# Decoder step: index scores of the sample group with pages as weights, its keys in rows of 512 columns, and another order of loads and taps

## What was changed

- Index scores: each transposed index page is the weight of a matmul whose moving operand is the eight index queries, so that the scores come out with keys on the partitions; one relu for all sequences, a multiplication by the head weights and a reduction on VectorE, and four transposes take the place of the relu per sequence and of the one-hot matmuls.
- Keys: four pages of a sequence are transposed into one tile, and the queries are multiplied with rows of 512 columns. The logits of the new token are computed between the key pages, in a row, and transposed once.
- Values: five buffers in place of four, a fifth group of pages loaded among the keys.
- VectorE does the sample group's scores and top-k right after the prompt's masks. Of its 124 taps 36 stay in the sample stage; in attention there is one per pair in blocks 0 to 4 and two in blocks 5 to 7.
- The prompt values are loaded when the keys have been used, the bias when the sample's probabilities have been transposed, ahead of the last three groups of value pages.

The diff, cut to its core (buffers and their places are left out, but for the values'):

```diff
@@ -217,7 +217,7 @@
...
-TAPS_SAMPLE, TAPS_IN = (32, 24, 20), (0, 0, 1, 1, 1, 1, 1, 1)
+TAPS_SAMPLE, TAPS_IN = (6, 30), (1, 1, 1, 1, 1, 2, 2, 2)
@@ -466,7 +472,10 @@
...
-    vpg += [rw.again(4096).take("s_v_pages2", [P, NPG, DA]), rh.again(kis_at).take("s_v_pages3", [P, NPG, DA])]
+    vpg += [rw.again(4096).take("s_v_pages2", [P, NPG, DA]), rh.again(kis_at).take("s_v_pages3", [P, NPG, DA]),
+            rxz.again(lg_at).take("s_v_pages4", [P, NPG, DA])]
+    vals = r.take("s_values", [64, DA])
+    assert kis_at + 8 * S <= CT * 4 * T
 
@@ -672,7 +681,7 @@
@@ -681,31 +690,30 @@
...
+            if b == 4:
+                sp.wait_ge(masked, 1)
+                sp.wait_ge(si_c, 1)
             for q in range(NPG):
-                sp.dma_start(vpg[b % 4][:, q, :], A["cache_v"][0, bass.ds(page(NPG * b + q), 1)].rearrange("a p h d -> p (a h d)")).then_inc(v4_in[b % 4], 16)
-
-        for r in range(2):
-            sp.wait_ge(kv_out[r], 64)
+                sp.dma_start(vpg[b % 5][:, q, :], A["cache_v"][0, bass.ds(page(NPG * b + q), 1)].rearrange("a p h d -> p (a h d)")).then_inc((v4_in + pages_in)[b], 16)
+
         for i in range(DB * NPG):
             if i >= 4:
                 sp.wait_ge(sk_t, i - 3)
             sp.dma_start(kpg[i % 4][:, :], A["cache_k"][0, bass.ds(page(i), 1)].rearrange("a p h d -> p (a h d)")).then_inc(k_in[i % 4], 16)
-            if i == 3 * NPG - 1:
-                sp.wait_ge(si_t, DB)
             if i == 4 * NPG - 1:
-                sp.wait_ge(si_w, DB)
-            if i % NPG == NPG - 1 and i // NPG < 4:
+                sp.wait_ge(si_w, 1)
+            if i % NPG == NPG - 1 and i // NPG < 5:
                 v_pages(i // NPG)
-        for b in range(4, DB):
-            sp.wait_ge(sv_t, b - 3)
-            v_pages(b)
-
-        sp.wait_ge(s_att, 1)
+        for r in range(2):
+            sp.wait_ge(kv_out[r], 64)
+        sp.wait_ge(sk_s, DB * NPG)
+        sp.dma_start(v_[:, :, :], o["v_prompt"][0, 0].rearrange("(t p) h d -> p t (h d)", p=P)).then_inc(v_in, 16)
+        sp.wait_ge(sp_t, 1)
         toeplitz = bass.AP(toep_d.tensor, P - 1, [[NH * 384 - 1, P], [384, NH], [1, 2 * P]])
         sp.dma_start(bt[:, :, :], toeplitz).then_inc(bt_in, 16)
-        for r in range(2):
-            sp.wait_ge(kv_out[r], 64)
-        sp.dma_start(v_[:, :, :], o["v_prompt"][0, 0].rearrange("(t p) h d -> p t (h d)", p=P)).then_inc(v_in, 16)
+        for b in range(5, DB):
+            sp.wait_ge(sv_t, b - 4)
+            v_pages(b)
@@ -1092,31 +1097,36 @@
...
-        act.activation(rself[:, :], ps[0:NH, 4, 0:DB], ACT.Relu, scale=DH ** -0.5).then_inc(si_r, 1)
-        for b in range(DB + 1):
-            if b == 4:
+        act.wait_ge(si_t, 1)
+        act.activation(rself[:, :], ps[0:NH, 3, 64:64 + DB], ACT.Relu, scale=DH ** -0.5).then_inc(si_r, 1)
+        for b in range(DB):
+            act.wait_ge(si_t, b + 1)
+            if b >= 2:
+                act.wait_ge(si_s, b)
+            act.activation(kis[b % 2][:, :], ps[0:DH, b % 2, :], ACT.Copy).then_inc(si_c, 1)
+            if b == 3:
                 act.wait_ge(in_c, 3 * NIN)
                 act.wait_ge(qbd_z, 1)
                 for m in range(CT):
                     for e in range(2):
                         ins = act.activation(qbd[64 * e:64 * e + 64, m, 2 * m + e:DB * 64:64 + NH], qx[64 * e:64 * e + 64, m, S:T], ACT.Copy)
                 ins.then_inc(qbd_ok, 1)
-            if b < DB:
-                act.wait_ge(si_t, b + 1)
-                if b >= 2:
-                    act.wait_ge(si_s, b)
-                act.activation(kis[b % 2][:, :], ps[0:DH, b % 2, :], ACT.Copy).then_inc(si_c, 1)
-            if b >= 1:
-                n = b - 1
-                act.wait_ge(si_s, n + 2)
-                if n >= 2:
-                    act.wait_ge(si_w, n - 1)
-                act.activation(rsm[n % 2][:, 0:PAST], ps[0:NH, 2 + n % 2, :], ACT.Relu, scale=DH ** -0.5).then_inc(si_r, 1)
+        act.wait_ge(si_s, DB + 1)
+        act.activation(srl[:, :, :].rearrange("p a h -> p (a h)"), ps[:, 2, 0:DB * NPG * NH], ACT.Relu, scale=DH ** -0.5).then_inc(si_r, 1)
+        act.wait_ge(srb_in, 32)
+        act.activation(srb[:, :, :], srb1[:, :].unsqueeze(1).to_broadcast([32, DB, NH]), ACT.Copy).then_inc(srb_ok, 1)
         for n in range(DB * NPG):
             act.wait_ge(sk_t, n + 1)
-            if n >= 2:
-                act.wait_ge(sk_s, n - 1)
-            act.activation(kpt[n % 2][:, :, :], ps[:, n % 2, :].rearrange("p (m n) -> p m n", m=CT), ACT.Copy).then_inc(sk_c, 1)
+            b, q = divmod(n, NPG)
+            if n == NPG:
+                for r in range(2):
+                    act.wait_ge(kv_out[r], 64)
+            if q == 0 and b >= 2:
+                act.wait_ge(sk_s, NPG * (b - 1))
+            act.activation(kpt[b % 2][:, :, q * P:(q + 1) * P], ps[:, n % 2, :].rearrange("p (m n) -> p m n", m=CT), ACT.Copy).then_inc(sk_c, 1)
+            if n == NPG:
+                act.wait_ge(si_s, DB + 2)
+                act.activation(slf[:, :], ps[0:1, 2, 256:320], ACT.Copy).then_inc(si_c, 1)
...
         act.wait_ge(sv_t, DB)
-        act.activation(adds[:, 0:DA], ps[0:64, 2, :], ACT.Copy).then_inc(sl_c, 1)
+        act.activation(vals[:, :], ps[0:64, 2, :], ACT.Copy).then_inc(sl_c, 1)
@@ -1499,10 +1509,20 @@
...
+        def sample_scores():
+            dve.wait_ge(si_r, 1)
+            dve.tensor_tensor(rsw[:, :], rself[:, :], wT[:, :], ALU.mult).then_inc(si_d, 1)
+            dve.wait_ge(si_r, 2)
+            weights = ps[:, 3, 0:64].rearrange("p (b h) -> p b h", b=DB)
+            for q in range(NPG):
+                of = slice(q, DB * NPG, NPG)
+                ins = dve.tensor_tensor(sps[:, of, :], srl[:, of, :], weights, ALU.mult)
+            self_.link(ins)
+            dve.tensor_reduce(ssT[:, :, :].rearrange("p q b -> p b q"), sps[:, :, :].rearrange("p (b q) h -> p b q h", q=NPG), AX.X,
+                              ALU.add).then_inc(si_d, 1)
+
         def sample_top_k():
-            dve.wait_ge(srb_in, 32)
-            dve.tensor_copy(srb[:, :, :], srb1[:, :].unsqueeze(1).to_broadcast([32, DB, NH])).then_inc(srb_ok, 1)
-            dve.wait_ge(si_w, DB)
+            dve.wait_ge(si_w, 1)
             dve.tensor_copy(ssc[:, 0:PAST], ps[0:DB, 6, :])
@@ -1681,15 +1704,15 @@
...
         dve.wait_ge(u_ok, 3 * CT)
-        dve.wait_ge(in_c, 3 * (NIN - 1))
         dve.wait_ge(aux_c, AUX_CONV)
         dve.wait_ge(conv_out, 48)
+        dve.wait_ge(in_c, 3 * NIN)
+        sample_scores()
+        sample_top_k()
+        sample_taps()
         taps(TAPS_SAMPLE[0])
-        sample_taps()
-        sample_top_k()
+        sample_softmax()
         taps(TAPS_SAMPLE[1])
-        sample_softmax()
-        taps(TAPS_SAMPLE[2])
         sample_heads()
         dve.wait_ge(ksm_out, 32)
@@ -2198,55 +2221,64 @@
         pe.wait_ge(aux_c, AUX_IN)
         pe.wait_ge(wsel_ok, 2)
 
-        def combine(n):
-            pe.wait_ge(si_r, n + 2)
-            pe.matmul(ps[0:DB, 6, :], wsel[:, n, :], rsm[n % 2][:, 0:PAST], start=(n == 0), stop=(n == DB - 1)).then_inc(si_w, 1)
-
+        pe.matmul(ps[:, 3, 0:64], ones[0:NH, :], wdiag[:, :, :].rearrange("k b h -> k (b h)"), start=True, stop=True)
         pe.wait_ge(si_c, 1)
         for b in range(DB):
-            mm = pe.matmul(ps[0:NH, 4, b:b + 1], qis[:, b, :], kws[0:DH, b:b + 1], start=True, stop=True)
+            mm = pe.matmul(ps[0:NH, 3, 64 + b:65 + b], qis[:, b, :], kws[0:DH, b:b + 1], start=True, stop=True)
         mm.then_inc(si_s, 1)
-        for b in range(DB):
-            pe.wait_ge(kip_in[b // 2], 16 * 2 * NPG)
-            if b >= 2:
-                pe.wait_ge(si_c, b)
+        for b in range(DB + 1):
+            if b < DB:
+                pe.wait_ge(pages_in[b // 2], 16 * 2 * NPG)
+                if b >= 2:
+                    pe.wait_ge(si_c, b)
+                for q in range(NPG):
+                    mm = tr(ps[0:DH, b % 2, q * P:(q + 1) * P], kip[:, NPG * b + q, :])
+                mm.then_inc(si_t, 1)
+            if b >= 1:
+                n = b - 1
+                pe.wait_ge(si_c, n + 2)
+                for q in range(NPG):
+                    at = (NPG * n + q) * NH
+                    mm = pe.matmul(ps[:, 2, at:at + NH], kis[n % 2][:, q * P:(q + 1) * P], qis[:, n, :], start=True, stop=True)
+                mm.then_inc(si_s, 1)
+
+        def index_scores():
+            pe.wait_ge(si_d, 1)
+            pe.matmul(ps[0:DB, 7, 0:1], rsw[:, :], ones[0:NH, 0:1], start=True, stop=True)
+            pe.wait_ge(si_d, 2)
             for q in range(NPG):
-                mm = tr(ps[0:DH, b % 2, q * P:(q + 1) * P], kip[:, NPG * b + q, :])
-            mm.then_inc(si_t, 1)
-            pe.wait_ge(si_c, b + 2)
-            if b >= 2:
-                pe.wait_ge(si_r, b)
-            pe.matmul(ps[0:NH, 2 + b % 2, :], qis[:, b, :], kis[b % 2][:, :], start=True, stop=True).then_inc(si_s, 1)
-            if b == 1:
-                pe.wait_ge(si_r, 1)
```

(81 more changed lines are left out.)

## What the kernel has to compute

```python
s  = relu(einsum('bthd,bsd->bths', q_idx, k_idx) * 64**-0.5)       # k_idx: cached pages + the new token
sc = einsum('bths,bth->bts', s, w_idx * 8**-0.5)                    # index scores, 513 keys
_, idx = lax.top_k(sc, 128)
logits = einsum('bthd,btkhd->bthk', q, k[idx]) * 64**-0.5 + bias    # T5 relative bias
attn   = einsum('bthk,btkhd->bthd', softmax(logits), v[idx])
```

## The kernel as it stood

| | us |
|---|---|
| time, median of 3 (1842.94 to 1850.37) | 1849.29 |
| the profiled execution | 1848.77 |
| its span | 1847.0 |
| TensorE busy | 1678.3 (91%) |
| VectorE busy | 1106.0 (60%) |
| GpSimd busy | 787.1 (43%) |
| ScalarE busy | 656.4 (36%) |

### One profiled run, no edit

The page is one execution under the profiler, slowest core; times in us unless marked ns, Lnnn a source line. Parts: engine busy times, 40 slices in busy tenths (PEclk is TensorE's granted clock), DMA queues, the critical chain, the costliest instruction groups (busy, mean ns, idle before and its releaser), DMA issues.

```text
span 1847.0 us, 27778 instructions
## 1 busy us (share of the span) xinstructions
PE 1678.3 (91%) x10191; PEld 1532.3 (83%) x10191; DVE 1106.0 (60%) x1818; ACT 656.4 (36%) x1436; POOL 787.1 (43%) x439
## 2 busy tenths in 40 slices
PE   5479999999898799968999789999999999999998
PEld 3379889997372578758898689999999999999998
DVE  0463689999964477655764774455455455455466
ACT  4334568582221565341333343132032032122123
POOL 0412124423997388528631124344344334434431
PEclk9689999999697799979997889999999999999999
DMA  7301122222253200224431011111111111111112
GB/s 256 103 18 41 46 58 67 58 76 78 66 163 91 69 1 1 66 84 114 126 110 40 2 45 58 47 48 45 48 54 37 57 47 41 52 46 47 47 39 97
DMA packets 150722, 119.61 MB, mean 65 GB/s; under 512 B 11108, under 2 KB 132188, under 8 KB 150322
## 3 DMA queue, kind: packets, MB, share of 16 engines
q1 hardware_dynamic: 140437, 111.15, 19.7%
q10 hardware_dynamic: 10157, 6.67, 1.2%
HBM read 102.46 MB, written 16.00 MB: 64 GB/s over the span
## 4 chain that ended last, share of the span: by engine, by line
PE 81%; issue 5%; DVE 5%; ACT 4%; POOL 2%; DMA 2%; SPq 1%; ACTq 0%; DVEq 0%; POOLq 0%
PE ps L2028 57%; PE ps L2020 5%; PE ps L2321 3%; PE ps L2303 3%; PE ps L2267 2%; POOL w_lo L772 1%; PE ps L2609 1%; PE ps L2241 1%; PE ps L2045 1%; PE ps L2128 1%; PE ps L2203 1%; PE ps L2219 1%; PE ps L2129 1%; POOL w_hi L770 1%; PE ps L2457 1%
## 5 line engine op out<-in xcount | busy, mean ns | idle before, releaser
L2028 PE MATMUL ps<-h_hi,w_hi 128*128 128x344 f32 (+3 forms) x1784 | 581.3, 326 | 25.6 <-POOL w_lo L772 10.6
L2028 PE MATMUL ps<-h_lo,w_hi 128*128 128x344 f32 (+3 forms) x1784 | 575.5, 323 | 0.0
L2028 PE MATMUL ps<-h_hi,w_lo 128*128 128x344 f32 (+3 forms) x1784 | 575.2, 322 | 0.0
L770 POOL TENSOR_SCALAR w_hi<-w_raw 128x1024 fp32r<-128x1024 f32 (+1 forms) x125 | 141.0, 1128 | 872.9 <-PE ps L2028 693.3
L2028 PEld LDWEIGHTS ps<-h_hi,w_hi 128*128 128x128 f32 (+1 forms) x1784 | 338.4, 190 | 33.8 <-DVE xT L1752 12.6
L2028 PEld LDWEIGHTS ps<-h_lo,w_hi 128*128 128x128 f32 (+1 forms) x1784 | 338.5, 190 | 2.6
L2028 PEld LDWEIGHTS ps<-h_hi,w_lo 128*128 128x128 f32 (+1 forms) x1784 | 338.6, 190 | 0.4
L772 POOL TENSOR_TENSOR w_lo<-w_raw,w_hi 128x1024 fp32r<-128x1024 f32 (+1 forms) x125 | 334.2, 2674 | 10.4
L1955 DVE TENSOR_TENSOR xT<-xT,ps 128x344 f32<-128x344 f32 x240 | 123.0, 513 | 152.7 <-PE ps L2028 152.1
L1936 DVE SCALAR_TENSOR_TENSOR up_conv<-up,fw,up_conv 128x1024 f32<-128x1024 f32 x44 | 61.2, 1391 | 205.7 <-ACT upl L1380 205.7
L2028 PE MATMUL ps<-g_hi,w_hi 128*128 128x344 f32 (+2 forms) x528 | 169.7, 321 | 3.2 <-DVE xT L1955 3.2
(11 more groups left out here) (365 smaller groups left out, 2731.9 us busy)
## 6 DMA issues: line engine op xcount, KB each, us to landing
w_raw<-in_w_up SPq DMA_DIRECT2D x44, 512.0 KB, 3.7
w_raw<-in_w_in SPq DMA_DIRECT2D x24, 512.0 KB, 3.6
w_raw<-in_w_o SPq DMA_DIRECT2D x24, 512.0 KB, 4.0
w_raw<-in_w_down SPq DMA_DIRECT2D x22, 512.0 KB, 3.7
s_k_page<-in_cache_k SPq DMA_DIRECT2D x32, 256.0 KB, 2.8
s_v_pages<-in_cache_v SPq DMA_DIRECT2D x32, 256.0 KB, 2.9
x_spill<-xT SPq DMA_DIRECT2D x1, 4128.0 KB, 12.5
x_tok<-in_x_prompt SPq DMA_DIRECT2D x2, 2048.0 KB
```

Source lines behind the costliest of these rows:

```text
L770: pool.tensor_scalar(view(wh), view(wr), 1.0, 0.0, ALU.mult, ALU.add).then_inc(w_hi, 1)
L2028: mm = pe.matmul(out, view(w)[:, k, m0:m0 + m], x(k), start=(k == 0 and q == 0), stop=(k == ktiles - 1 and q == 2))
```

## A guess before measuring

TensorE's chain from the sample group's index scores over keys and values into prompt attention was taken as the bound; 22 + 2 + 4 + 11 = 39 us saved, less 2 us, gave 1812 us, range 1801 to 1825.

## On the chip

The kernel now needs 1.2% less time.

| | before | after |
|---|---|---|
| time, median of 4 (us) | 1846.91 | 1824.41 |
| lowest to highest | 1842.94 to 1850.37 | 1821.9 to 1828.18 |
| ratio | | 0.9881 (95% interval 0.9848 to 0.9913) |
| span of the profiled execution | 1847.0 | 1823.8 |

The change made the kernel 22.5 us faster; 37 us were forecast. The last column is what the stage that ends there gave (+) or cost (-), from the unrounded points; it adds up to the 23.2 us by which the spans differ.

What follows compares the result with a forecast made beforehand.

Steps and rivals of the forecast that it cites:

- the index part: Sample group's index scores on TensorE: four transposes and four short matmuls per sequence, evictions overlapped; 18 us, 22 us saved.
- the keys and the self term: Sample group's keys stage: about 58 us for keys, some 2 us saved; the new token's 4.5 us move into load waits.
- the loads of bias and prompt values: Start of prompt attention: both load while the values are worked on, which removes the 11.0 us wait.
- the taps: Forty taps moved into attention on VectorE, 0.75 us each, just fit block 5's 0.80 us idle per head; 2 us off.
- The rows of 512 columns: Keys stage on TensorE: matmuls of 512 columns need fewer weight loads, but loading then limits; some 2 us saved.
- GpSimd's cap: Block 2 of attention: GpSimd's first convolution steps end near 590 us, start no earlier than 592, gain capped about 40 us.

## Afterwards

### Why the gain came, and was smaller than forecast

**The forecast as a whole.** The forecast was 22 us from the index part, 6 from the keys and the self term (the logits of the new token), 11 from the loads of bias and prompt values, less 2 for the taps: 37 us. In the two profiled executions these came to 18.4, 0.7, 8.2 and -6.1 us (-3 without an early fall of TensorE's clock), and the other stages to 2.0. Every term came out worse than forecast. The 1824.4 us measured lie 0.6 us inside the range stated, 1801 to 1825 us, and that is luck: as a gain on the 1849.3 us that the kernel before had then, the range was 24 to 48 us, and 22.5 us were gained. The median of the kernel before came down to 1846.9 us with its later execution.

**The main cause.** The kernel before with the new index part alone (pages as weights, one relu for all sequences, the head weights on VectorE, and VectorE's top-k ahead of its taps) took 1823.0 us, 22.3 us less, where the whole change gave 22.5. In that kernel the index part itself fell from 39.7 to 18.2 us. The rest of the change is worth little in sum: loads +8 us, taps -3 to -6 us, the keys stage under 1 us. That makes 3 to 6 us where the medians differ by 0.2, and what is left lies within what one execution differs from another: of the two profiled executions the one with the index part alone reached its first key page 5.8 us earlier, with the same work up to there on TensorE.

**The index part: right.** The forecast was 18 us in place of 40. The profiled execution took 21.2 us, the other five with this part 17.9 to 20.0. Before, a sequence was a chain of transposes, an eviction, two products of 512 columns and a relu between them; after, the eviction of one sequence lies beside the matmuls of the one before. At half clock a sequence went from 5.34 to 2.79 us. Of the 2.55 us saved, 1.8 are the second product, the sum of the heads, which VectorE now does once for all sequences, and 0.7 are TensorE's wait for the eviction. The scores themselves cost TensorE the same in either form, 1.87 us; their new form paid by what it let go, not by cheaper matmuls. The forecast counted the short matmuls and the overlap and did not name the sum of the heads. The clock sets the rest: at full clock a sequence takes 1.55 us, at half 2.79 us, and the executions differ in when the granted clock falls from 1.0 to 0.5.

**The keys: the step that failed.** The forecast had the keys with the self term fall from 64.7 to about 58.7 us (2 us from the keys and 4 us from the self term, whose work would move into waits). They took 64.0. The parts that went wrong:

- The rows of 512 columns give nothing. Eight matmuls of 128 columns took 1.02 us per page, two passes of 512 take 1.00 us. The Trainium skill, "TensorE: Matmul & The Clock Gate", section "Back-to-back issue gap", gives 134 cycles for 128 columns and 518 for 512 as the gap of an isolated matmul, so four short ones against one long differ by 3%; the trace agrees with the proportion. For a sustained stream of weight loads and matmuls the same section gives about 81 and 131 ns, by which four short ones would take 2.5 times one long one; this trace, with fp32 matmuls, does not show that.
- The loads are the limit, as forecast, but were sized too short. The sum counted four rounds of four key and four value pages at 8.8 us, twelve pages and a tail. The rounds took 9.1 us, the first was issued 1.9 us after the first key page's transposes began, and the first page behind the last round was transposed 3.1 us after its issue. Start, rounds, landing and the rest, 1.9 + 36.5 + 3.1 + 22.6, come to the 64.0 us (rounded), where the forecast had 35 + 17.4 + 5 = 57.4: it left out the start and the landing, 5.0 us. Counted in the same way the stage before was 1.9 + 28.9 + 2.9 + 31.0 = 64.7 us, with three rounds. The work behind the last round got 8.4 us shorter, and the fourth round took it back.
- That the loads bind is shown: with the key pages ahead of value groups 1 to 4 this stage took 55.9 us. That the fifth group of value pages, a fourth round where there were three, ate what the move of the self term gave is read from the traces; it was not tried alone.

**The loads of bias and prompt values: right, mis-sized.** The whole wait of 11.0 us was counted. From attention's first matmul to block 1 it was 19.1 us before and 10.9 after, 8.2 us less; with these two loads alone put back it took 8.5 us longer, and the kernel 1832.2 us beside 1823.1. Before, the scores of the first pairs were computed while the loads were under way: the 11.0 us are the time from the issue of the prompt values to their landing, and TensorE stood still for 8.9 of them (5.28, 0.32 and 3.32 us). In the changed kernel 0.9 us of such idle time was left. So about 3 us of what was counted were not there to gain.

**The taps in attention: the other step that failed.** The forecast held that VectorE's idle 0.80 us per pair of block 5 covers a tap of 0.75 us, and took off 2 us. It does not: the copy that TensorE waits for comes behind the taps, and each pair of block 5 got 0.15 us longer (27.2 us for eight in place of 26.0). Blocks 5 and 6 took 27.2 and 31.1 us in all four profiled executions with two taps per pair, and 26.0 and 30.4 in all three with one; blocks 5 to 7 lost 2.2 us. At the end of attention, where no further pair hides it, the copy came 0.8 us later, TensorE's idle time rose from 0.92 to 1.71 us, and 13 us became 14; in two of the four executions the clock fell to half right behind that wait, and they became 17. With the 40 taps put back into the sample stage these two blocks took 26.0 and 30.4 us again, the end 12.8 us, and the kernel 1817.4 us beside 1823.1. The intervals of the times overlap; the stage times carry this. The sixteen of the forty taps that went into blocks 0 and 1 cost nothing; the second tap per pair in blocks 5 to 7 does.

**GpSimd's cap: right, and not reached.** GpSimd was to be done with its first convolution steps near 590 us, so that block 2 of attention, which needs bias tiles from it, was to start no earlier than 592 us. Its first bias tiles were ready at 594.6 us, and block 2 started at 604.4, since the sample stage ended later than forecast. With the key pages ahead of value groups 1 to 4 the cap bound: VectorE waited 2.65 us for the tiles, and block 2 started at 594.2 us.

### What to carry to other kernels

When a chain of short matmuls and evictions runs once per sequence, look for a layout of the small results in which what follows them can be done once for all: here keys on the partitions, one relu, and the sum of the heads on VectorE. Taking that sum off TensorE and letting an eviction lie beside other matmuls made this gain; the matmuls that were turned round cost what they had cost. Where a stage is fed by a queue, count its time from the first issue to the last landing, and ask for each load in that queue whether it is needed in this stage at all; a buffer more can lengthen the stage that it is filled in. Idle time of an engine covers added work only if nothing behind that work in its order releases the engine that sets the time, and the last turn of a pipeline has no turn behind it to hide in.

### What the runs showed of the hardware

TensorE's clock stood at half though the engine had no idle gap: from 460 to 470 us after the change it was busy 10.00 of 10 us, with transposes and matmuls of eight columns, at a granted clock of 0.50 (1.2 GHz). It also fell without one: in the kernel with the taps put back TensorE was busy in every moment from 454 to 460 us with the same work, and the granted clock was 1.00 up to 458 us, 0.85 from 458 to 459 and 0.50 from 459 to 460. In the index part before the change it was 0.50 as well, with matmuls of 512 columns whose weights were 64 by 8 and 8 by 8: 8.64 us busy of 10 from 460 to 470 us, idle 0.68 us per sequence. From 450 to 470 us the mean granted clock with the new index part was between 0.62 and 0.74 in six executions, and the index part took 17.9 to 21.2 us with it. At the end of attention two executions with the same order of work on TensorE and the same wait of 1.71 us kept the full clock for the next sixteen matmuls (1.90 us), and two did not (2.63 and 3.01 us).

Eight fp32 matmul instructions of 8 columns with 64 by 128 weights took as long as two of 512 columns with 64 by 8 weights: 1.87 us each at half clock, in the index part after and before the change.
